# GpSimd computes the rests of weight units 6, 8 and 10

## What was changed

GpSimd computes the rests of units 6, 8 and 10, each as soon as ScalarE has rounded the unit, and counts them on a semaphore of their own, `pool_split`. VectorE leaves these three out. The waits of TensorE and SyncE on a unit's rest go by `split_of`, which names the semaphore and the count for each unit. Operands, shapes and results are the same.

```diff
+        POOL_SPLIT = (6, 8, 10)
+
+        def split_of(u):
+
+            if u in POOL_SPLIT:
+                return sem("pool_split"), POOL_SPLIT.index(u) + 1
+            return sem("unit_split"), u + 1 - sum(p <= u for p in POOL_SPLIT)
...
                 if u >= RING:
-                    sp.wait_ge(sem("unit_split"), u - RING + 1 + step * n)
+                    done, count = split_of(u - RING)
+                    sp.wait_ge(done, count + step * n)
...
                 if u not in EARLY:
-                    pe.wait_ge(sem("unit_split"), u + 1 + later)
+                    done, count = split_of(u)
+                    pe.wait_ge(done, count + later)
...
             nc.gpsimd.memset(one[:], 1.0).then_inc(sem("ones_set"), 1)
+
+            for u in POOL_SPLIT:
+                pool.wait_ge(sem("hi_done"), u + 1)
+                nc.gpsimd.tensor_tensor(wlo[u % RING][:], raw[u % RING][:], whi[u % RING][:].bitcast(f32), ALU.subtract) \
+                    .then_inc(sem("pool_split"), 1)
             pool.wait_ge(sem("msk_loaded"), 16)
...
             def lo(u, n=0, step=0):
 
-                if u >= NU:
+                if u >= NU or u in POOL_SPLIT:
                     return
                 dve.wait_ge(sem("hi_done"), u + 1 + step * n)
```

More of the change, by code:

```diff
@@ L482, in by_feature @@
                         else:
-                            pe.wait_ge(sem("unit_split"), u + 1)
+                            done, count = split_of(u)
+                            pe.wait_ge(done, count)
                         for k in ks:
```

## What the kernel has to compute

```python
h = rms_norm(x, norm_mix_pre[l])
proj = h @ w_in[l]
p_sb = proj[..., :SB_COLS]                      # q, k, v of the attention branch
p_rw = proj[..., SB_COLS:SB_COLS + RW_COLS]     # the recurrent branch
...
# in rwkv7_time_mix, with p = p_rw:
p = p + (token_shift(p) - p) * mu
r, k, v = p[..., :o1], p[..., o1:o2], p[..., o2:o3]
...
a = jax.nn.sigmoid((a0 + xa @ a_up).astype(jnp.float32))
kk = (k * k_k).astype(jnp.float32).reshape(B, S, H, N)
kk = kk / jnp.maximum(jnp.linalg.norm(kk, axis=-1, keepdims=True), 1e-12)
k = k.astype(jnp.float32) * (1.0 + (a - 1.0) * k_a)
```

## The kernel as it stood

| | |
|---|---|
| time, median of 3 | 852.21 us (851.96 to 852.42) |
| the profiled execution's own time | 853.91 us |
| its span | 852.0 us |
| PE busy | 839.8 us (99%) |
| DVE busy | 546.1 us (64%) |
| ACT busy | 394.4 us (46%) |
| POOL busy | 5.9 us (1%) |
| mean granted TensorE clock | 0.995 of full speed |
| VectorE's rests of whole units (`wlo<-raw,whi`) | 122 of 2.29 us |

### One profiled run, no edit

One profiled execution on the slowest core, in us unless ns is written; L12 is line 12 of the kernel. 1 busy time (PEld: TensorE's weight loads), 2 busy tenths in 40 slices (PEclk: granted clock), 3 DMA queues, 4 the chain that ended last, 5 costly groups with the idle time before them and its releaser, 6 DMA issues.

```text
span 852.0 us, 16571 instructions
## 1 busy us (share of the span) xinstructions
PE 839.8 (99%) x7276; PEld 773.3 (91%) x7276; DVE 546.1 (64%) x606; ACT 394.4 (46%) x457; POOL 5.9 (1%) x8
## 2 busy tenths in 40 slices
PE   9999999999999999999999999999999999999997
PEld 8989889898989999999999989988998999999996
DVE  5998755546788655555557656595754765566554
ACT  6652331366367434343447354446544533344432
POOL 0000010000000000000000000000000000000000
PEclk9998999999999999999999999999999999999999
DMA  9845513131674665646553754536433465555531
GB/s 299 282 150 177 167 54 102 54 99 53 241 244 132 198 199 196 194 151 200 194 198 100 246 170 136 175 124 206 176 103 123 140 228 174 180 193 183 178 133 49
DMA packets 97002, 140.62 MB, mean 165 GB/s; under 512 B 2480, under 2 KB 79408, under 8 KB 96944
## 3 DMA queue, kind: packets, MB, share of 16 engines
q1 hardware_dynamic: 96512, 139.36, 50.0%
q10 hardware_dynamic: 432, 0.39, 0.2%
HBM read 138.69 MB, written 1.05 MB: 164 GB/s over the span
## 4 chain that ended last, share of the span: by engine, by line
PE 88%; DVE 6%; ACT 2%; issue 2%; DMA 2%; SPq 0%; ACTq 0%; DVEq 0%
PE PS L427 86%; DMA raw<-in_w_in_dram 2%; DVE wlo L1627 2%; PE PS L530 1%; ACT whi L1201 1%; DVE rw L1689 1%; DVE diff L1686 0%; DVE stg L1684 0%; DVE Gm L1781 0%; ACT st L1201 0%; PE PS L673 0%; PE PS L1037 0%; DVE cs L1706 0%; DVE wlo L1664 0%; DVE krs L1719 0%
## 5 line engine op out<-in xcount | busy, mean ns | idle before, releaser
L1627 DVE TENSOR_TENSOR wlo<-raw,whi 128x2048 fp32r<-128x2048 f32 x122 | 279.4, 2291 | 136.8 <-ACT whi L1201 136.5
L1201 ACT ACTIVATE whi<-raw 128x2048 fp32r<-128x2048 f32 (+1 forms) x130 | 241.2, 1858 | 181.3 <-PE PS L427 177.7
L427 PE MATMUL PS<-xh,whi 128*128 128x256 f32 x1136 | 322.4, 287 | 0.9 <-ACT xh L1201 0.7
L427 PE MATMUL PS<-xh,wlo 128*128 128x256 f32 x1136 | 317.2, 284 | 0.1
L427 PE MATMUL PS<-xl,whi 128*128 128x256 f32 x1136 | 315.2, 284 | 0.0
L427 PEld LDWEIGHTS PS<-xh,whi 128*128 128x128 f32 x1136 | 217.9, 193 | 5.9 <-issue 3.3
L427 PEld LDWEIGHTS PS<-xh,wlo 128*128 128x128 f32 x1136 | 217.2, 193 | 0.3 <-DVE wlo L1664 0.3
L427 PEld LDWEIGHTS PS<-xl,whi 128*128 128x128 f32 x1136 | 215.7, 193 | 1.1
L427 PE MATMUL PS<-whi,fh 128*128 128x512 f32 x216 | 84.4, 391 | 0.0
L427 PE MATMUL PS<-wlo,fh 128*128 128x512 f32 x216 | 84.4, 391 | 0.0
L427 PE MATMUL PS<-whi,fl 128*128 128x512 f32 x216 | 84.1, 389 | 0.0
(11 more groups left out here) (310 smaller groups left out, 1045.0 us busy)
## 6 DMA issues: line engine op xcount, KB each, us to landing
raw<-in_w_in_dram SPq DMA_DIRECT2D x32, 1024.0 KB, 5.3
raw<-in_w_up_dram SPq DMA_DIRECT2D x16, 1024.0 KB, 5.3
raw<-in_w_down_dram SPq DMA_DIRECT2D x16, 1024.0 KB, 4.9
raw<-in_w_ffn_gate_dram SPq DMA_DIRECT2D x11, 1024.0 KB, 5.3
raw<-in_w_ffn_up_dram SPq DMA_DIRECT2D x11, 1024.0 KB, 5.4
raw<-in_w_ffn_down_dram SPq DMA_DIRECT2D x11, 1024.0 KB, 5.0
raw<-in_w_kv_mem_dram SPq DMA_DIRECT2D x8, 1024.0 KB, 5.4
raw<-in_w_o_dram SPq DMA_DIRECT2D x4, 1024.0 KB, 8.0
```

The lines of the kernel that those rows point to most:

```text
L427: return nc.tensor.matmul(o, l, r, start=start, stop=stop, **kw)
L1201: return nc.scalar.activation(o, i, f, **kw)
L1627: V.tensor_tensor(wlo[u % RING][:], raw[u % RING][:], whi[u % RING][:].bitcast(f32), ALU.subtract) \
```

## A guess before measuring

TensorE, busy 99%, was taken to keep just ahead of VectorE up to about 61 us. Undisturbed overlap gave 852.2 - 4.6 = 847.6 us; exclusion (0.65), weighted, some +2 us. Predicted 854.1 us, range 847.2 to 856.2.

## On the chip

New time over old: 1.0072, so slower.

The changed kernel takes 858.45 us (858.09 to 858.51, 4 runs), the kernel before 852.23 us in the same runs: a ratio of 1.0072, 95% interval 1.0055 to 1.009. It is slower by 6.2 us.

A forecast was written before the change was run, and what follows sets the result against it.

The forecast's parts named there:

- the exclusion as the likelier case: GpSimd's subtractions and VectorE instructions reading two SBUF tiles shut each other out; chance 0.65, forecast slightly slower.
- the first victim: The squares of the keys on VectorE, wanted at 37.75 us, would end near 42.2 behind GpSimd's unit 6 subtraction.
- the length of the first wait: TensorE, done with unit 4 at 40.46 us, waits about 1.7 us ahead of its gather.
- what VectorE loses: Under exclusion VectorE loses 3.2 and 3.5 us at two collisions, saves 4.4; the keys' reciprocal comes 2.3 us later.
- the third meeting: Unit 10, behind the reciprocal: TensorE has slack in its weights, GpSimd's result is ready a unit ahead; no charge.
- the weights of the branches: Under exclusion: +0.5 us if the gather's wait halves the clock, +2.3 if not, about +5 if both; weighted some +2.
- the +5: Under exclusion, the sum in us if both the gather's wait and the reciprocal's delay cost time: about +5.
- the slow clock as a fixed part of the kernel before: TensorE at half speed over 62 to 69 us, behind the wait for the reciprocal, costs about 3.4 us.
- undisturbed overlap: GpSimd works beside VectorE unhindered; the reciprocal's wait (1.18 us) and slow stretch (3.4) go: 847.6 us.

## Afterwards

### Why the prediction was right about the direction and wrong about the size

**The main cause.** The change costs 6.2 us because GpSimd's subtraction, which reads two SBUF tensors for 4.67 us, and VectorE's instructions with two SBUF inputs, or its scaling from SBUF to SBUF, exclude each other. VectorE lost 4.3 to 4.4 us at each of the three meetings and saved 2.2, and TensorE, which runs just behind VectorE up to about 75 us, waited 5.4 us (3.0 for the squares of the keys, 0.9 for the reciprocal of their norms, 1.5 for an evacuation) where it had waited 1.2. With the same GpSimd subtractions added to the kernel before for nothing, and all rests left on VectorE, it took 863.6 us against 852.2; with GpSimd filling zeros in the changed kernel in place of subtracting, 851.3 us.

The Trainium skill, "SBUF — State Buffer", section "SBUF: two separate sides", calls the port pair shared by the two engines an exclusive lock: against a VectorE instruction in a 2-port mode, and against one with two SBUF inputs only where GpSimd reads SBUF. The runs agree: beside the subtraction an instruction with two SBUF inputs went from 0.69 to 4.41 us, beside a fill of zeros it kept 0.69, and one with an input in PSUM kept 0.68 us beside the subtraction. The scaling by a column, with one SBUF tensor, is stopped by both (0.35 to 4.70 us beside the subtraction, to 1.98 beside the fill). The Trainium skill, "VectorE: DVE Perf Modes", section "Mode 2×_2P — use both read ports for one tensor", says that `tensor_scalar` can use both read ports for its one tensor. The stop by the fill fits that; which mode the scaling ran in, no run shows.

**Right: the exclusion as the likelier case**, and with it the direction. **Right: the first victim**, the squares of the keys, for which TensorE had not waited before.

**Wrong: the length of the first wait.** The prediction had TensorE wait 1.7 us for the squares, taking them to end 1.2 us behind GpSimd. It took 3.0 us. The scaling ahead of the squares was stopped as well, so that its remaining three instructions and the squares both came behind GpSimd, and GpSimd's operation was 4.67 us long rather than 4.3 (twice the recorded 2.13 us of half the length).

**Wrong: what VectorE loses.** The prediction charged VectorE 3.2 and 3.5 us at the first two meetings (the 3.5 from no row of the trace), and so had the reciprocal of the keys' norms 2.3 us later. VectorE lost 4.3 us at each, and the reciprocal came 4.2 us later. So TensorE still waited for it, 0.9 us, although the wait for the squares and the slow clock behind it had already held TensorE up.

**Wrong: the third meeting was left out.** The prediction held that TensorE has slack behind the reciprocal, and charged nothing there. The rest of unit 10 is indeed ready in time, but its subtraction stops a product on VectorE, the evacuation behind that comes late, and TensorE waits 1.5 us more; with that unit alone on GpSimd the kernel took 854.2 us against 853.4.

**Wrong: the weights of the branches.** The prediction computed +0.5 us (slow clock at the first wait alone), +2.3 (at the reciprocal alone) and about +5 (both, no terms given), and weighted them to +2. Both waits came and both brought a slow stretch. That the profiled spans lie 4.6 us apart, near the +5, is partly luck: the prediction charged 3.4 us of time for a slow stretch, while each of the two measured 3.4 us at half clock, which costs 1.7. Together they cost what the single one of the kernel before had cost (6.8 against 6.9 us at half clock), and the 4.6 us are nearly all waits: 5.4 - 1.2 = 4.2.

**Wrong: the slow clock as a fixed part of the kernel before.** The prediction counted about 3.4 us of time for the slow stretch behind the reciprocal, to be gained or shifted. That was one execution's (853.9 us, 6.9 us at half clock). In another of 852.1 us, close to the median, the same wait of 1.18 us had no slow stretch behind it and 3.4 us at half clock began at about 157 us: half the loss. The median of before so holds about 1.7 us less slow clock than its first profile, while all four runs of the changed kernel lie within 0.4 us of its profile. 4.6 + 1.7 = 6.3 us is close to the measured 6.2. That the median run before has the shorter stretch is read from that one profile; its other runs, 850.7 to 854.4 us, were not all profiled. For the same reason the gain of 4.6 us that the prediction gave to undisturbed overlap is too large; by this account some 1.2 + 1.7 = 2.9 us, an estimate, could have been gained. No run shows undisturbed overlap: with GpSimd filling zeros, which still stopped the scaling for 1.6 us, the kernel was faster by 0.9 us, with an interval that includes no difference.

### What to carry to other kernels

Before work goes from VectorE to GpSimd, list the VectorE instructions that it will run beside. Here those with two SBUF inputs, and a scaling from SBUF to SBUF, stood still until GpSimd's subtraction was done (0.69 us became 4.41, 0.35 became 4.70), and one with a PSUM input did not (0.68 us). A 4.7 us operation moved to save 2.3 us on a chain without slack must stand beside PSUM readers or idle time of VectorE. And a slow stretch of TensorE's clock in one profile is not yet part of the kernel: look at a second profile, or at the spread of the times, before it enters a sum.

### What the runs showed of the hardware

A VectorE instruction that is held out by GpSimd was recorded as busy for the whole time (4.70 us for one of 0.35), so the loss appears as longer instructions and no wait names GpSimd; the reverse was seen too (5.90 us for a GpSimd operation of 4.67). A GpSimd fill that reads nothing stopped the scaling for 1.6 us and two-input instructions not at all (0.48 and 0.69 us beside it, as without it). TensorE's clock fell to half behind a 3.0 us wait in the changed kernel, but not behind the same 3.0 us wait with unit 6 alone on GpSimd, whose products behind the wait took 1.89 us instead of 3.44.
